# Routing and expert stage: placement of U blocks, of the own rows' gathers and steps, and the order of the last V blocks

**Trace summary.** How to read it: one execution, slowest core, us unless ns; L and a number is a source line. 1 busy time by engine, 2 the same in 40 slices (tenths; PEclk the granted TensorE clock), 3 DMA queues, 4 the chain that set the end, 5 groups by cost and what they waited for, 6 DMA issues and landing times. The chain is left out here.

```text
span 2904.6 us, 37279 instructions
## 1 busy us (share of the span) xinstructions
PE 2776.7 (96%) x14083; PEld 2345.1 (81%) x14083; DVE 2001.4 (69%) x3508; ACT 1074.5 (37%) x1560; POOL 875.5 (30%) x578
## 2 busy tenths in 40 slices
PE   7999989989998999989988999999999999999998
PEld 6777878865787778878656899989899998998776
DVE  7865353877426863355364599897789988898877
ACT  3222243355424222242243336556333333333333
POOL 0000000023110000000021347666777777775220
PEclk9999999999999999999998999999999999999999
DMA  8954413110434953513011245657898888888994
GB/s 280 292 211 123 116 58 104 58 54 16 112 97 138 284 188 94 125 58 111 3 33 60 103 141 178 201 190 227 340 330 328 323 319 317 321 326 317 352 350 181
DMA packets 306536, 541.68 MB, mean 186 GB/s; under 512 B 19288, under 2 KB 199868, under 8 KB 288700
## 3 DMA queue, kind: packets, MB, share of 16 engines
q1 hardware_dynamic: 212704, 376.67, 38.3%
q0 software_dynamic: 36864, 134.23, 12.6%
q10 hardware_dynamic: 56796, 28.45, 3.5%
HBM read 498.90 MB, written 38.82 MB: 185 GB/s over the span
## 5 line engine op out<-in xcount | busy, mean ns | idle before, releaser
L183 PE MATMUL ps<-query_h_hi,expert_u_hi 128*128 128x384 f32 (+1 forms) x1152 | 398.7, 346 | 2.3 <-DVE query_h_lo L844 2.2
L183 PE MATMUL ps<-query_h_lo,expert_u_hi 128*128 128x384 f32 (+1 forms) x1152 | 394.5, 342 | 0.0
L2416 POOL TENSOR_TENSOR expert_u_lo<-feat,expert_u_hi 128x1024 fp32r<-128x1024 f32 x142 | 349.5, 2462 | 109.9 <-ACT expert_u_hi L2678 108.6
L183 PE MATMUL ps<-expert_v_hi,expert_w_hi 128*128 128x512 f32 x768 | 302.6, 394 | 10.6 <-DVE expert_w_lo L2584 7.6
L183 PE MATMUL ps<-expert_v_hi,expert_w_lo 128*128 128x512 f32 x768 | 301.2, 392 | 0.0
L183 PE MATMUL ps<-expert_v_lo,expert_w_hi 128*128 128x512 f32 x768 | 301.0, 392 | 0.0
L2589 DVE TENSOR_TENSOR expert_v_lo<-peer_s,expert_v_hi 128x1024 fp32r<-128x1024 f32 x128 | 206.8, 1616 | 123.2 <-ACT expert_v_hi L2686 122.4
L183 PE MATMUL ps<-ffn_h_hi,ffn_w_hi 128*128 128x512 f32 x704 | 279.7, 397 | 4.3 <-DVE ffn_h_lo L523 2.0
L183 PE MATMUL ps<-ffn_h_lo,ffn_w_hi 128*128 128x512 f32 x704 | 275.8, 392 | 0.0
L183 PE MATMUL ps<-ffn_h_hi,ffn_w_lo 128*128 128x512 f32 x704 | 275.8, 392 | 0.0
L246 DVE TENSOR_TENSOR ffn_w_lo<-ffn_w_raw,ffn_w_hi 128x2048 fp32r<-128x2048 f32 x64 | 146.5, 2289 | 159.5 <-ACT ffn_w_hi L230 159.5
(11 more groups left out here) (510 smaller groups left out, 6118.1 us busy)
## 6 DMA issues: line engine op xcount, KB each, us to landing
feat<-in_expert_u_blocks SPq DMA_DIRECT2D x64, 1024.0 KB, 6.5
peer_s<-in_expert_v_blocks SPq DMA_DIRECT2D x64, 1024.0 KB, 8.6
gate_rows<-expert_gates SPq DMA_DIRECT2D x31, 768.0 KB, 10.3
ffn_w_raw<-in_w_down SPq DMA_DIRECT2D x22, 1024.0 KB, 5.0
ffn_w_raw<-in_w_gate SPq DMA_DIRECT2D x43, 512.0 KB, 7.4
ffn_w_raw<-in_w_up SPq DMA_DIRECT2D x43, 512.0 KB, 8.6
gate_rows<-in_w_mod SPq DMA_DIRECT2D x21, 1024.0 KB, 7.3
gate_rows<-in_w_ada SPq DMA_DIRECT2D x18, 1024.0 KB, 6.8
```

Source lines behind the costliest of these rows:

```text
L183: return nc.tensor.matmul(out, lhsT, rhs, start=start, stop=stop, skip_group_check=True)
L2416: nc.gpsimd.tensor_tensor(u_lo[:, n % 2, :, :], u_raw[:, n // 2 % 2, n % 2, :, :], u_hi[:, n % 2, :, :], ALU.subtract).then_inc(u_lo_done, 1)
```

**Starting point.**

| what | before |
|---|---|
| median of three runs | 2905.02 us (2904.06 to 2907.41) |
| span of the profiled execution; that execution's core, granted clock | 2904.6 us; core 0, 0.979 |
| PE / DVE / ACT / POOL busy over the span | 96% / 69% / 37% / 30% |
| PE idle on DVE marks (line 2560), 1540 to 2046 us | 10.3 us in 4 waits |
| PE busy, 2044 to 2080 us (start of the main loop) | 31.64 of 36 us |
| DMA share, 2000 to 2044 / 2044 to 2060 / 2060 to 2080 us | 0.79 / 1.02 / 0.97 |
| PE busy, 2100 to 2400 us | 300 of 300 us |
| DVE busy, 1850 to 1900 us (routing beside gates) | 48.59 of 50 us |

**Computes.**

```python
q = (xt @ w_query).reshape(T, 8, 2, 128)                  # T = 512 tokens
s = jnp.einsum('thpd,pkd->thpk', q, sub_keys)             # 2 x 128 key scores a head
s_top, i_top = lax.top_k(s, 16)
cand = (s_top[:, :, 0, :, None] + s_top[:, :, 1, None, :]).reshape(T, 8, 256)
best, pos = lax.top_k(cand, 16)
eidx = jnp.take_along_axis(cand_idx, pos, axis=-1)        # 8 * 16 experts of 16384 a token
g = jax.nn.softmax(best, axis=-1)
a = jax.nn.gelu(jnp.einsum('thkd,td->thk', expert_u[eidx], xt), approximate=False)
out = jnp.einsum('thk,thkd->td', g * a, expert_v[eidx])   # then residual, RMS norm, store
```

**Patch.**

- The number of U blocks ahead of the main loop stays 56 (10 + 2 + 40 + 4 in place of 10 + 40 + 6): one U block is put between the list transposes and the first gate batch of the second and of the third tile, and 4 rather than 6 stand behind the batches.
- POOL issues the first four gathers of the own tile ahead of weighing batch 28 (of 32) of the third tile, after waiting for the whole routing; the next two after the gate products; then three more gathers after each of four `u_rest`.
- DVE does own steps 0 to 11 ahead of the main loop (before `weigh(0)`), and the other 244 are spread over the loop.
- V blocks 126 and 127 are worked by tile: 126 on tiles 0 and 1, 127 on tiles 0 and 1, then 126 and 127 on tile 2.

```diff
--- before.py
+++ after.py
@@ -2190,9 +2190,11 @@
     SHARES, HS = 4, 2
     NS = 8
     FIRST = 10
-    LAST = 6
+    LAST = 4
     EVERY = (2, 2, 4)
-    AHEAD = FIRST + sum(PER_TILE // e for e in EVERY) + LAST
+    AHEAD = FIRST + ND - 1 + sum(PER_TILE // e for e in EVERY) + LAST
+    EARLY = 12
+    ROUTED_AT = 28
     KEPT = 48
     ORDER = ((0, 0), (1, 0), (0, 1), (0, 2), (1, 1), (0, 3), (1, 2), (1, 3), (2, 0), (2, 1),
              (2, 2), (2, 3), (3, 0), (3, 1), (3, 2), (3, 3))
@@ -2223,10 +2225,10 @@
     def own_steps():
 
         units = [5 if AHEAD + c < NB else 2 for c in range(NB - 6)] + [0] * 6
-        out, n, reached = [], 0, 0
+        out, n, reached = [], EARLY, 0
         for c in range(NB):
             reached += units[c]
-            k = min(-(-2 * NE * reached // sum(units)), 2 * NE) - n
+            k = EARLY + min(-(-(2 * NE - EARLY) * reached // sum(units)), 2 * NE - EARLY) - n
             if n < NE:
                 k = min(k, NE - n)
             if out and n == NE and NE - 1 in out[-1]:
@@ -2437,20 +2439,28 @@
                     u_rest(n)
                 done = FIRST
                 for i in range(ND):
+                    if i:
+                        u_rest(G + done)
+                        done += 1
                     for n in range(i * PER_TILE, (i + 1) * PER_TILE):
+                        if n == (ND - 1) * PER_TILE + ROUTED_AT:
+                            pool.wait_ge(routed, TT * SHARES)
+                            for k in range(4):
+                                gather(k)
                         weigh_marks(n)
                         if (n + 1) % EVERY[i] == 0:
                             u_rest(G + done)
                             done += 1
-                for n in range(G + AHEAD - LAST, G + AHEAD):
-                    u_rest(n)
-                pool.wait_ge(routed, TT * SHARES)
-                for k in range(4):
-                    gather(k)
+                u_rest(G + AHEAD - LAST)
                 pool.wait_ge(gate_up, BATCHES)
                 for k in range(4, RING):
                     gather(k)
-                u_rest(G + AHEAD)
+                gathered = RING
+                for n in range(G + AHEAD - LAST + 1, G + AHEAD + 1):
+                    u_rest(n)
+                    for k in range(EARLY // LAST):
+                        gather(gathered)
+                        gathered += 1
                 for c in range(NB):
                     if AHEAD + c + 1 < NB:
                         u_rest(G + AHEAD + c + 1)
@@ -2625,6 +2635,8 @@
                     shares_of_head(listed_tiles)
                     listed_tiles += 1
 
+                for k in range(EARLY):
+                    own_step(k)
                 last = Chain(dve, final_chain)
 
                 def store_ready(n, i):
@@ -2762,6 +2774,9 @@
                 for i in range(ND):
                     if i:
                         list_cols(i)
+                        gelu(done)
+                        u_round(G + done + 2)
+                        done += 1
                     for n in range(i * PER_TILE, (i + 1) * PER_TILE):
                         gate_cols(n)
                         if (n + 1) % EVERY[i] == 0:
@@ -2846,21 +2861,16 @@
                         ins = mm(nc, out, u_lo[:, j, k, :], h[0][:, k, 0:TD], False, k == DC - 1)
                     ins.then_inc(dot_up, 1)
 
-                def sums_of(m):
-
-                    j = m % 2
+                def tile_sums(m, i):
+
+                    j, tok = m % 2, slice(i * P, (i + 1) * P)
                     pe.wait_ge(v_lo_done, m + 1)
                     pe.wait_ge(w_lo_done, m + 1)
-                    for i in range(ND):
-                        tok = slice(i * P, (i + 1) * P)
-                        for half in range(2):
-                            at = slice(half * 512, half * 512 + 512)
-                            ins = split_products(nc, b.ps[:, 2 * i + half, :], (w_hi[:, j, tok], w_lo[:, j, tok]),
-                                                 (v_hi[:, j, at], v_lo[:, j, at]), m == 0, m == NB - 1)
-                        if m == NB - 1:
-                            ins.then_inc(y_whole[i], 1)
-                    if m < NB - 1:
-                        ins.then_inc(y_up, 1)
+                    for half in range(2):
+                        at = slice(half * 512, half * 512 + 512)
+                        ins = split_products(nc, b.ps[:, 2 * i + half, :], (w_hi[:, j, tok], w_lo[:, j, tok]),
+                                             (v_hi[:, j, at], v_lo[:, j, at]), m == 0, m == NB - 1)
+                    return ins
 
                 def turn_lists(i):
                     pe.wait_ge(listed, i + 1)
@@ -2899,6 +2909,8 @@
                 for i in range(ND):
                     if i:
                         turn_lists(i)
+                        dots_of(done)
+                        done += 1
                     for n in range(i * PER_TILE, (i + 1) * PER_TILE):
                         gates(n)
                         if (n + 1) % EVERY[i] == 0:
@@ -2907,10 +2919,16 @@
                 for a in range(AHEAD - LAST, AHEAD):
                     dots_of(a)
                 pe.wait_ge(gate_out, BATCHES)
-                for m in range(NB):
-                    sums_of(m)
+                for m in range(NB - 2):
+                    for i in range(ND):
+                        ins = tile_sums(m, i)
+                    ins.then_inc(y_up, 1)
                     if AHEAD + m < NB:
                         dots_of(AHEAD + m)
+                for m, i in ((NB - 2, 0), (NB - 2, 1), (NB - 1, 0), (NB - 1, 1), (NB - 2, 2), (NB - 1, 2)):
+                    ins = tile_sums(m, i)
+                    if m == NB - 1:
+                        ins.then_inc(y_whole[i], 1)
 
 
 def output_jobs(b, w_src, o):
```

**After the run.** Change in run time: +0.17%.

The changed kernel takes 2910.99 us (median; 2906.9 to 2912.4) against 2905.2 us before in the same comparison: ratio 1.0017, 95% interval 1.0011 to 1.0023. It is 5.8 us slower; the forecast was 2901 us, 2892 to 2908.

The account below looks back on a forecast made before the run. PE was taken to bound the stage (busy 300 of 300 us), so only its gaps could be won. The start's 2 to 3 us and the end's 1.2 us summed to 4 us: 2901 us, 8 in 10 between 2892 and 2908.

Parts of the forecast that it names:

- its price for the start of the main loop: Start of the main loop: begins at about 2046 us, the 4.4 us loss behind it goes; worth 2 to 3 us.
- Two U blocks fill two waits of 4.05 us at the turn of the lists, 8.1 us won.: Turns of a tile's lists: a U block of about 4.2 us fits each of two 4.05 us PE waits; 8.1 us won.
- The four early gathers make the last gate batches some 4 us later, and PE waits.: Ahead of the last four gate batches: four gathers at about 1.24 us of POOL each delay them some 4 us.
- The loop starts at about 2046 us, because 12 steps of 1.22 us begin some 4 us behind 2022.57.: Before weigh(0): DVE's 12 own steps wait for the last tile's shares, so the loop starts at 2046 us, before at 2044.
- PE is ready for the loop near 2040 us, with no further wait for U.: Ahead of the main loop: about 4 us is left, with PE ready near 2040 instead of 2044 us.
- The loss of 4.4 us, which PE had in the first 36 us of the loop, goes.: First 36 us of the main loop: the 4.4 us that PE lost there before should go.
- 1.2 us at the end.: End of the kernel: output tile 0 is whole six matmuls (1.37 us) earlier, so 1.2 us are won.
- The strongest way to the other side: Main loop's start: 12 steps hold the first V block until 2056 us, PE's clock falls, 2911 us; slower had chance 0.10.
- the slowing of own steps beside POOL: Own steps before weigh(0): 1.22 us each, slowed when POOL works beside them; one took 5.33 us.

**Why the prediction was wrong.**

The main cause: 12 own steps (each DVE's work on one gathered row of the own tile) ahead of the main loop, with the gathers that feed them set between POOL's U remainders (the low parts that PE needs to finish a U block). With nothing but these taken out (all 256 own steps in the loop) the kernel took 2892.3 us, against 2911.0 us with them and 2905.2 us before the change. Counted in the profiles from DVE's first marks of the stage, so that no difference from earlier stages enters, the span ends 15.1 us earlier without them (1157.5 and 1172.6 us; 1167.3 before the change). The prediction's step that failed is its price for the start of the main loop: the first V block near 2046 us and the loss behind it gone. From the first marks that is some 309 us, and 314.8 was measured; and of the loss only 1.3 us went.

Term by term:

- *Two U blocks fill two waits of 4.05 us at the turn of the lists, 8.1 us won.* Right. PE gained 4.2 and 3.9 us of busy time in the two stretches. With those blocks and the new order at the end alone, the first V block came 7.3 us earlier (299.6 and 307.0 us from the first marks) and the kernel took 2898.0 us.
- *The four early gathers make the last gate batches some 4 us later, and PE waits.* Right. Weighing began 2.8 us later (2012.42 and 2009.61 us), 3.7 from the first marks, and PE waited 5.0 us where it had waited 1.1. But this was no loss in all. Without own steps ahead, the early gathers put off the first V block by 5.3 us (305.0 against 299.6 us from the first marks), and the stretch from there to the remainder of the sixth V block took 35.8 us with them and 43.7 without: with them PE waited for nothing there and DVE never for a row, without them DVE waited 7.0 us for rows between 2030 and 2095 us. In all the span ends 2.4 us earlier with them (1157.5 and 1159.8 us); the medians, 2892.3 and 2898.0 us, also hold differences from ahead of this stage.
- *The loop starts at about 2046 us, because 12 steps of 1.22 us begin some 4 us behind 2022.57.* The mechanism was right, the size was off: this is the first term that failed. The steps began at 2028.1 us and took 20.6 us where 14.6 had been put down. Two of them took 4.02 and 3.86 us; in each, POOL's subtraction of 2.35 us for a U remainder ran. The last row was asked for at 2040.67 us and was used at 2047.56 us, with the DMA share at 1.06 from 2028 to 2048 us. The first V block came at 2051.1 us.
- *PE is ready for the loop near 2040 us, with no further wait for U.* This failed too. POOL works in program order, and three gathers now stand between two of the last U remainders. In the first such group a gather waited 1.44 us for an own step to use its row. In the second none waited, but the subtraction and three issues put 6.8 us from one remainder to the next, where a U block takes PE about 4.2 us. So PE waited 1.94 and 2.34 us for U remainders. The trace before had shown as much: three gathers at the prediction's 1.24 us and a subtraction of 2.4 us make 6.1 us. How tightly DVE, POOL and PE hang together here showed when the first V block's weights were made ahead of the own steps: the steps began 9.0 us later from the first marks, POOL stood still for 9.9 us, PE waited 11.6 us for a U remainder, and the kernel took 2920.8 us.
- *The loss of 4.4 us, which PE had in the first 36 us of the loop, goes.* This failed, and for the most part not for want of rows. From the first V block to the remainder of the sixth it is 41.2 us before, 39.9 after, and 35.8 with no step ahead. PE's waits inside this stretch did fall, from 4.3 to 1.2 us. But behind the wait of 5.42 us the clock had fallen, and the first V block took 6.79 us instead of 4.12: these 2.7 us and the wait of 1.2 us are nearly all of the 4.1 us by which the changed kernel is behind the one with no step ahead.
- *1.2 us at the end.* 0.8 us.

The strongest way to the other side that the prediction named (the 12 steps hold the first V block, PE idles, its clock falls, 2911 us) is what happened. It put that start at 2056 us, 5 us too late, so that its time came out at 2911 us is in part luck. It had the smallest chance, 0.10 for slower by over 0.2%; the measured 0.17% still lies in the 0.52 for a smaller change, while the time lies outside 2892 to 2908 us. The sum did name the slowing of own steps beside POOL (one took 5.33 us before), but left it little room: the steps can begin near 2027.3 us (2022.57, some 4 us, and 0.8 us for the last tile's shares), 12 steps at 1.22 us take 14.6 us, and from the last step to the first V block it was 2.4 us, which makes an estimate of 2044.4 us and leaves 1.6 us up to 2046. The two long steps alone took 5.4 us more than 1.22 us each.

On the long steps the Trainium skill ("SBUF — State Buffer", sections "Who interferes with whom" and "Summary: rules for kernel authors") says that a VectorE instruction with two SBUF inputs contends with a GpSimd instruction that reads SBUF, and that the second of them to issue blocks fully until the first is done. The trace agrees in size: an own step reads two SBUF operands, and 4.02 us is 1.22 + 2.35 + 0.45. It does not show the order: both long steps start in the profile ahead of the subtraction (by 0.57 and 0.42 us), and it is the step that grew. All 7 of the 128 U-row steps after the change that took over 1.3 us had a subtraction beside them, and none of the 107 without one took more than 1.25 us. No run here took POOL's subtraction away, so this share of the 20.6 us is read from the timeline and not shown by an experiment.

How the loss divides between the weights behind the steps and the U remainders behind the gathers stays open: the later gathers can't be issued before the steps that free their rows, so the two were never taken apart.

**What to carry to other kernels.**

Work pulled ahead into a stretch where its engine is idle is free only if no in-order queue that feeds the bottleneck is held up by it: look at what stands behind each new wait and each new instruction on every engine, not at the idle time alone, and count a wait of TensorE together with the low clock behind it (here 5.42 us and 2.7 us). Early transfers were worth it here as far as the ring of six rows held them (the span ends 2.4 us earlier with them than without, no own step ahead in either). That refills which wait for a consumer should stand behind, not between, the work that TensorE needs is what this suggests; no run moved the refills alone. Change one number at a time: parts that won 7.6 us alone were hidden in a change that lost 5.8 us.

**What the runs showed of the hardware that had not been expected.**

- Issuing an indirect gather of 128 rows takes POOL 0.94 us with DVE idle. In the trace after the change, each of the 32 gathers whose issue began while a U-row own step ran on DVE ended 0.81 to 0.83 us behind that step, and so took 1.68 to 1.98 us. Where the issue began first and the step 0.1 us behind it, as at 2039.43 and 2047.45 us, the issue took 0.94 us and the step 1.23 us: neither slowed the other.
- One own step more in a block than the ring has rows (seven V-row steps, six rows) made PE wait 6.07 us at the turn from U rows to V rows, where six steps made it wait 2.42 us: with eight own steps ahead the kernel took 2911.0 us, with four 2894.6 us, and 7.7 us of the difference arose at that turn.
